# A gMLP v projection computed token-major instead of feature-major

## The diff under test

The v stage keeps its eight 512 KB weight loads, but each now brings 256 of the 1024 input rows and 512 of the 1024 columns. A chunk of 128 tokens of h is stationary and 512 weight columns move: 30 matmuls for each load. Five PSUM banks hold the five token chunks, for four loads at a time, so v comes out with tokens on the partitions. ScalarE applies gelu straight into v_tok, five times after every fourth load. The state units and the last transposes of x are put at new places between the chunks.

```diff
-A_STEPS = (2, 5, 8)
+V_ORDER = [(0, 2, "x", 5), (1, 0, "a", 0), (1, 3, "a", 1), (1, 4, "x", 6), (2, 0, "a", 2), (2, 1, "x", 7),
+           (2, 2, "a", 3), (2, 4, "a", 4)] + \
+          [(3 + n // 3, 2 * (n % 3), "a", 5 + n) for n in range(12)] + \
+          [(7, c, "a", 17 + n) for n, c in enumerate((0, 1, 3, 4))]
...
+    def v_bank(L, c):
+        if c == 2:
+            return X[1][:, :]
+        return acc_of(L * N_TILES + T_V - 2 + c // 3)[:, c % 3, :]
...
+        def v_unit(L, i, hook):
+            T0, t = L * N_TILES, L * N_TILES + T_V + i
+            pe.wait_ge(w_split, t + 1)
+            w3 = [w[:, t % 2, :].rearrange("p (j k f) -> p k j f", j=4, k=2) for w in (w_hi, w_lo)]
+            for c in range(NCH):
+                if i == 0 and c in (0, 3):
+                    evacuated(pe, T0 + T_V - 2 + c // 3)
+                if i == 4:
+                    pe.wait_ge(v_out, 2 * NCH * L + c + 1)
+                o = v_bank(L, c).rearrange("p (j f) -> p j f", j=4)
+                tok = slice(P * c, P * (c + 1))
+                for kk in range(2):
+                    k = 2 * (i % 4) + kk
+                    for n, (x, w) in enumerate(((h_hi, 0), (h_hi, 1), (h_lo, 0))):
+                        last = mm(o, x[:, k, tok], w3[w][:, kk, :, :],
+                                  start=(k == 0 and n == 0), stop=(k == KC - 1 and n == 2))
+                if c == NCH - 1:
+                    last.then_inc(tile_done, 1)
+                elif i % 4 == 3:
+                    last.then_inc(v_mm, 1)
+                hook(c)
...
             for i in range(8):
-                def bursts(n):
-                    return lambda: a_burst(L, n)
-                hooks = [(s, bursts(3 * i + n)) for n, s in enumerate(A_STEPS) if 3 * i + n <= NU]
-                if i < 2:
-                    hooks.append((1, lambda: x_transposes(5 + 2 * i)))
-                hooks.append((6, (lambda: v_transposes(i - 1)) if i >= 1 else (lambda: x_transposes(6))))
-                tile(T0 + T_V + i, *h, hooks=hooks)
+                def v_hook(c):
+                    for what, n in at_v(i, c):
+                        if what == "x":
+                            x_transposes(L, n)
+                        else:
+                            a_burst(L, n)
+                v_unit(L, i, v_hook)
             for n in range(16):
...
-                if n == 0:
-                    hooks.append((6, lambda: v_transposes(7)))
+                if n < 2:
+                    pe.wait_ge(v_out, 2 * NCH * L + (7, 10)[n])
                 tile(T0 + T_UZ + n, *h, hooks=hooks)
...
             for i in range(8):
-                t = T0 + T_V + i
-                if i == 1:
-                    x_copy(7)
-                for n in range(3):
-                    if n == 2:
-                        v_copy(i - 1) if i >= 1 else x_copy(6)
-                    if 0 < 3 * i + n <= NU:
-                        a_copies(3 * i + n)
-                act.wait_ge(tile_done, t + 1)
-                if i >= 2:
-                    act.wait_ge(tp_ready, 16 * L + 8 + i - 1)
-                free(t, A(halves(c_buf[i % 2]), acc_of(t)[:, :, 0:HALF], ACT.Gelu_apprx_tanh))
+                for c in range(NCH):
+                    if i % 4 == 3:
+                        if c == NCH - 1:
+                            act.wait_ge(tile_done, T0 + T_V + i + 1)
+                        else:
+                            act.wait_ge(v_mm, 8 * L + 4 * (i // 4) + c + 1)
+                        A(v_tok[:, c, 512 * (i // 4):512 * (i // 4 + 1)], v_bank(L, c), ACT.Gelu_apprx_tanh)\
+                            .then_inc(v_out, 1)
+                    for what, n in at_v(i, c):
+                        if what == "x":
+                            x_copy(n)
+                        else:
+                            a_copies(n)
```

More of the change, by code:

```diff
@@ L58, with turn, at_v @@
 JOBS_LATER = [(0, 2, 0), (0, 2, 1)] + [(1, q, h) for q in range(3) for h in (0, 1)]
+def turn(t):
+    return t - 8 * (t // N_TILES + (t % N_TILES >= T_V + 8))
+def at_v(unit, chunk):
+    return [(what, n) for u, c, what, n in V_ORDER if (u, c) == (unit, chunk)]
 def order_uz():
@@ L221, in build @@
     tp_ready, tp_out, ln_ready = sem("tp_ready"), sem("tp_out"), sem("ln_ready")
+    v_mm, v_out = sem("v_mm"), sem("v_out")
     bt_mm, bt_ready, xw_ready, s_mm, s_out = sem("bt_mm"), sem("bt_ready"), sem("xw_ready"), sem("s_mm"), sem("s_out")
@@ L253, in evacuated @@
     def evacuated(eng, t):
-        eng.wait_ge(acc_free[t % 2], t // 2 + 1)
+        eng.wait_ge(acc_free[t % 2], turn(t) // 2 + 1)
+    def v_bank(L, c):
+        if c == 2:
+            return X[1][:, :]
+        return acc_of(L * N_TILES + T_V - 2 + c // 3)[:, c % 3, :]
     def halves(buf):
@@ L264, in _, with weight @@
     def _(sp):
-        def weight(t, slot):
-            sp.dma_start(w_st[:, slot, :], wts[t, :, :]).then_inc(w_landed[slot], 16)
+        def weight(t):
+            slot, n = t % 2, t % N_TILES - T_V
+            if 0 <= n < 8:
+                t0, cols = t - n % 4 - (n - n % 4) + 4 * (n // 4), slice(256 * (n % 4), 256 * (n % 4 + 1))
+                sp.dma_start(w_st[:, slot, :].rearrange("p (j c) -> p j c", j=4),
+                             wts[t0:t0 + 4, :, cols].rearrange("j p c -> p j c")).then_inc(w_landed[slot], 16)
+            else:
+                sp.dma_start(w_st[:, slot, :], wts[t, :, :]).then_inc(w_landed[slot], 16)
         def ada(n):
@@ L288, in _ @@
             if n in (7, 11):
[L289 to L302, removed]
-            sp.wait_ge(w_split, t - 1)
-            weight(t, t % 2)
-            if n == 0:
-                sp.wait_ge(sp_used, 8)
-            ada(n)
-        stream(82, DEPTH * N_TILES)
+                weight(n // 11)
+        for t in range(2, DEPTH * N_TILES):
+            sp.wait_ge(w_split, t - 1)
+            weight(t)
+            n = t - T_S5 - 1
+            if 0 <= n < 4 * len(JOBS_LATER):
+                if n == 0:
+                    sp.wait_ge(sp_used, 8)
+                ada(n)
         for k in range(KC):
@@ L364, in tile @@
             if t >= 2:
-                pe.wait_ge(acc_free[t % 2], t // 2)
+                pe.wait_ge(acc_free[t % 2], turn(t) // 2)
             a, s = acc_of(t), t % 2
@@ L428, in stat_bc, with x_transposes @@
             last.then_inc(rbc_ready, 1)
-        def transposes(src, n):
+        def x_transposes(L, j):
+            n = 8 * L + j
+            pe.wait_ge(conv_done, NCONV * L + 9 + j)
+            if j == 0:
+                pe.wait_ge(cum_ready, L + 1)
             if n > 0:
                 pe.wait_ge(tp_out, n)
+            if j == 6:
+                pe.wait_ge(bt_ready, NU * L + 2)
+            if j == 7:
+                pe.wait_ge(bt_ready, NU * L + 3)
             for c in range(NCH):
-                last = nc.tensor.transpose(xcols((X[0], X[1]), c), src(c), ident[:, :])
+                o = X[2][:, P:2 * P] if c == 0 else X[0][:, P * (c - 1):P * c]
+                off = chunk_off(c)
+                last = nc.tensor.transpose(o, xo[:, j % 2, off:off + P], ident[:, :])
             last.then_inc(tp_ready, 1)
@@ L473, in a_burst @@
                 c, g = A_UNITS[a]
-                if c == 0:
-                    pe.wait_ge(tp_out, 16 * L + 2 * (g + 1))
+                if a <= 4:
+                    pe.wait_ge(tp_out, 8 * L + (6, 6, 7, 8, 8)[a])
                 off = chunk_off(c)
@@ L490, in b_burst @@
                     pe.wait_ge(scan_done, L + 1)
-                    pe.wait_ge(tp_out, 16 * (L + 1))
+                    pe.wait_ge(v_out, 2 * NCH * (L + 1))
                 off = chunk_off(c)
@@ L563, in _ @@
             tile(T0, *h, ready=(hhi_ready, h_ready, L))
[L564 to L572, removed]
             for i in range(NCONV):
-                tile(T0 + T_CONV + i, *h, hooks=[(2, lambda: x_transposes(i - 11))] if i >= 11 else [])
+                tile(T0 + T_CONV + i, *h, hooks=[(2, lambda: x_transposes(L, i - 11))] if i >= 11 else [])
                 if i == 2:
@@ L660, in square @@
             A(c_buf[2 + k % 2][:, :], src, ACT.Square).then_inc(sq_ready, 1)
[L662 to L666, removed]
         act.wait_ge(c_in, 16)
@@ L736, in x_copy @@
             def x_copy(j):
-                tp_copy(x_tok[:, :, P * j:P * (j + 1)], 16 * L + j)
-            def v_copy(j):
-                tp_copy(v_tok[:, :, P * j:P * (j + 1)], 16 * L + 8 + j)
+                dst = x_tok[:, :, P * j:P * (j + 1)]
+                act.wait_ge(tp_ready, 8 * L + j + 1)
+                A(dst[:, 1:NCH, :], X[0][:, :].rearrange("p (c n) -> p c n", n=P), ACT.Copy)
+                A(dst[:, 0, :], X[2][:, P:2 * P], ACT.Copy).then_inc(tp_out, 1)
             for i in range(NCONV + 1):
@@ L773, in _ @@
                     A(ex[:, :, :, :], ex[:, :, :, :], ACT.Exp).then_inc(ex_ready, 1)
-                if i == NCONV:
-                    x_copy(5)
-                    a_copies(0)
                 if i >= 1:
@@ L809, in load_cum @@
```

(9 more changed lines are left out.)

## The program it belongs to

```python
proj = h @ w_in
xbc_raw, z_m, dt_raw, u_raw, v_raw, z_g, gl_m, gl_g = jnp.split(
    proj, _split_points(IN_SIZES), axis=-1)
y_m, h_fin = _ssd_branch(xbc_raw, dt_raw, z_m, h0, ...)     # conv, chunked scan, gated norm
y_g = _gmlp_branch(u_raw, v_raw, z_g, ln_w, ln_b, w_sp, b_sp)

def _gmlp_branch(u_raw, v_raw, z, ln_w, ln_b, w_sp, b_sp):
    u = jax.nn.gelu(u_raw)
    v = layer_norm(jax.nn.gelu(v_raw), ln_w, ln_b)          # over the 1024 features
    vg = v.reshape(bsz, l // GMLP_CHUNK, GMLP_CHUNK, N_GROUPS_GMLP, GMLP_GROUP_DIM)
    s = jnp.einsum('gts,bnsgc->bntgc', w_sp, vg) + b_sp.T[None, None, :, :, None]
    return u * s.reshape(bsz, l, D_GMLP) * jax.nn.silu(z)
```

## Where the time went without the edit

| what | value |
|---|---|
| median of three runs | 1675.49 us (1673.02 to 1678.88) |
| profiled execution's span | 1675.7 us |
| TensorE matmul busy | 1539.2 us (92%) |
| VectorE, ScalarE, GpSimd busy | 1115.6 us (67%), 457.9 us (27%), 672.1 us (40%) |
| v stage of the first layer | about 196.8 to 279.7 us |
| TensorE's wait for gm (L512) in the uz stage | 3.3 us in the first layer, 3.5 us in the second |
| VectorE busy from 320 to 340, 380 to 400, 400 to 420, 420 to 440 us | 19.79, 19.72, 19.37, 19.73 us |
| TensorE matmul busy in the same four stretches | 13.87, 17.75, 16.99, 18.95 us |

### Profiler output for the unedited kernel

How to read it: one execution, slowest core, us unless ns; L and a number is a source line. 1 busy time by engine, 2 the same in 40 slices (tenths; PEclk the granted TensorE clock), 3 DMA queues, 4 the chain that set the end, 5 groups by cost and what they waited for, 6 DMA issues and landing times. The chain is left out here.

```text
span 1675.7 us, 25325 instructions
## 1 busy us (share of the span) xinstructions
PE 1539.2 (92%) x9950; PEld 1478.4 (88%) x9950; DVE 1115.6 (67%) x1604; ACT 457.9 (27%) x950; POOL 672.1 (40%) x369
## 2 busy tenths in 40 slices
PE   6798999888899999998978989988889999999996
PEld 1788989788899999998968988878889999999996
DVE  5798946889946788889357987479897561111143
ACT  2311242565513200001123223335644230000020
POOL 2344435222234455554533533333233245555551
PEclk9899999889989999999988989989989899999998
DMA  8112221433321544433122213233333132222212
GB/s 317 39 51 65 70 89 57 139 94 95 101 70 58 189 151 151 137 142 125 63 101 63 66 51 96 68 95 109 103 97 101 51 113 76 76 76 76 76 63 76
DMA packets 81453, 160.74 MB, mean 96 GB/s; under 512 B 6658, under 2 KB 49794, under 8 KB 80836
## 3 DMA queue, kind: packets, MB, share of 16 engines
q1 hardware_dynamic: 35088, 123.92, 22.1%
q10 hardware_dynamic: 46260, 35.31, 7.0%
HBM read 151.70 MB, written 7.50 MB: 95 GB/s over the span
## 5 line engine op out<-in xcount | busy, mean ns | idle before, releaser
L339 POOL CAST w_hi<-w_st 128x1024 fp32r<-128x1024 f32 x178 | 205.9, 1157 | 960.7 <-PE acc L373 516.0
L373 PE MATMUL acc<-h_hi,w_hi 128*128 128x320 f32 x2336 | 562.8, 323 | 7.7 <-ACT h_hi L893 4.0
L373 PE MATMUL acc<-h_lo,w_hi 128*128 128x320 f32 x2336 | 544.7, 315 | 7.9 <-DVE h_lo L1017 4.4
L373 PE MATMUL acc<-h_hi,w_lo 128*128 128x320 f32 x2336 | 544.6, 315 | 0.0
L343 POOL TENSOR_TENSOR w_lo<-w_st,w_hi 128x1024 fp32r<-128x1024 f32 x178 | 464.2, 2608 | 14.3
L373 PEld LDWEIGHTS acc<-h_hi,w_hi 128*128 128x128 f32 x2336 | 400.2, 195 | 17.5 <-issue 11.4
L373 PEld LDWEIGHTS acc<-h_lo,w_hi 128*128 128x128 f32 x2336 | 400.8, 193 | 11.5 <-DVE h_lo L1017 7.4
L373 PEld LDWEIGHTS acc<-h_hi,w_lo 128*128 128x128 f32 x2336 | 403.6, 194 | 0.0
L1105 DVE SCALAR_TENSOR_TENSOR cv<-raw,convw_sb,cv 128x642 f32<-128x642 f32 x128 | 141.0, 1102 | 4.5
L934 DVE SCALAR_TENSOR_TENSOR ada_acc<-ada_st,sc,ada_acc 128x512 f32<-128x512 f32 x112 | 133.4, 1231 | 2.2
L885 ACT ACTIVATE c_buf<-acc 128x640 f32<-128x640 f32 x32 | 22.6, 705 | 392.6 <-PE acc L373 392.6
(11 more groups left out here) (181 smaller groups left out, 1918.0 us busy)
## 6 DMA issues: line engine op xcount, KB each, us to landing
w_st<-in_wts SPq DMA_DIRECT2D x178, 512.0 KB, 3.5
cum_bc<-cum_dram ACTq DMA_DIRECT2D x80, 256.0 KB, 4.6
ada_st<-in_wada SPq DMA_DIRECT2D x33, 512.0 KB, 3.5
ada_pre<-in_wada SPq DMA_DIRECT2D x15, 512.0 KB, 9.5
xr<-in_xT SPq DMA_DIRECT2D x1, 2560.0 KB, 12.0
xr<-in_xT ACTq DMA_DIRECT2D x1, 2560.0 KB, 13.3
x_mid<-xr ACTq DMA_DIRECT2D x1, 2560.0 KB, 8.6
xr<-x_mid ACTq DMA_DIRECT2D x1, 2560.0 KB, 9.0
```

Source lines behind the costliest of these rows:

```text
L339: nc.gpsimd.tensor_copy(w_hi[:, slot, :], w_st[:, slot, :]).then_inc(s_pool, 1)
L373: last = mm(a[:, hf, 0:HALF], w[:, s, cols], x[:, k, hf * HALF:(hf + 1) * HALF], start=(k == 0 and n == 0), stop=(k == KC - 1 and n == 2))
```

## Measured

About level: a run takes 0.42% more time than it did.

After the change the kernel takes 1681.70 us (median of four runs, 1680.39 to 1682.59), against 1674.26 us before (median of four, 1672.98 to 1678.88). The ratio is 1.0042, 95% interval 1.0025 to 1.0059: slower by 0.4%, about 7 us. The profiled execution after took 1680.39 us and its span is 1678.7 us.

A forecast was written before the change was run, and what follows sets the result against it. VectorE's scan was taken to set when the next stage can run; starting about 1 us earlier and lasting 3 us less, it gives 4 us a layer, 8 in all: 1667 us, range 1659 to 1676.

The forecast's parts named there:

- the wait 3.1 earlier: V stage: TensorE's wait of about 3.1 us for VectorE's xo should go, bringing the last state unit that much earlier.
- The scan starts about 1 us earlier: V stage, each layer: later last state unit (5 us) against fewer transposes (3.3), no xo wait (3.1), later v copy (0.5).
- A 512-column matmul takes about 227 ns: V stage: if 14 ns stay per matmul, a tile takes 6.8 us instead of 7.1, saving 2 us a layer.
- ScalarE's work ahead of the last state: End of the v stage: ScalarE's v copy ahead of the last state moves it about 0.5 us later.
- The scan gets about 3 us shorter: VectorE's scan, each layer: about 1.5 GpSimd weight splits instead of 3 fall into its 22.9 us, 3 us less.
- The two together give 4 us a layer: Earlier scan start (about 1 us) plus shorter scan (3 us) give 4 us a layer, 8 in all.
- TensorE's wait for gm grows to about 9 us: Second burst of the stage after v: TensorE's wait for gm, behind the scan, grows from 3.3 to about 9 us.
- Most of what TensorE saves in the v stage isn't on the path: V stage: of naively 9 us a layer saved, most is hidden, as TensorE then waits for gm behind the scan.
- The savings of about 19 us: V stage, both layers: naive sum of faster matmuls, v transposes left out and the xo wait gone, 9 us a layer.
- The strongest way to slower: State units hit gelu and xw in the last tile: scan 4 us later, lower clock, near 1683 us; slower 0.08.

## Looking back

### Why the prediction was wrong

**The outcome.** The forecast was 1667 us, faster by 8; the kernel became slower by about 7 us (1681.70 against 1674.26 us, ratio 1.0042). The main cause is one place in ScalarE's order. The change moved ScalarE's copy of the sixth x transpose from ahead of the tanh of the last conv tile to behind it, and made TensorE's first state unit wait for this copy, as both use X[2]. ScalarE sat idle for 11.4 us in front of that tanh, the last 8 of them with the copy's input ready, and TensorE stood still for 6.0 us in the first layer and 6.1 us in the second. Behind each wait it ran at 0.50 of its clock for some microseconds. With that copy and the one of the first transposed B alone put back ahead of the tanh the kernel took 1665.94 us, 15.8 us less, and the scan started 7.3 and 8.6 us earlier. So the rest of the change does make the kernel faster, by 9.6 us against the 1675.54 us that the kernel before took beside it.

**The step that failed.** It was the start of the scan: "the wait 3.1 earlier" and, summed up, "The scan starts about 1 us earlier". The scan over the chunk states waits for the last state unit, and any new wait of TensorE ahead of the state units was put at nothing. Moving the x transposes later was taken as a pure gain, since VectorE's xo would then be ready. That wait did go. But the step looked only at who feeds TensorE there, and not at where the copy behind the transposes had gone in ScalarE's program, nor at what the new wait of the first state unit (for six x copies instead of two) would stand behind. The two kernels show both: `x_copy(5)` is gone from the end of ScalarE's conv loop, and the wait ahead of the first state unit counts six copies. In place of 1 us earlier, the scan started 6.3 us later in the first layer and 7.4 us in the second, counted from the same weight split.

**The steps that held.** With the two copies put back, each can be read by itself:

- A 512-column matmul takes about 227 ns: measured 0.23 us from start to start.
- The scan starts about 1 us earlier: 1.1 us in both layers with the copies back. That the sum comes out is in part luck. It put ScalarE's work ahead of the last state at 0.5 us later, and from TensorE's last product to the scan's start it took 1.1 us before and 1.2 with the copies back. It left out that the old wait of 3.1 us had a slow stretch behind it, which went with it: about 3.4 us at 0.50 of the clock in the first layer, worth some 1.7 us (an estimate from the windows below, of the kernel before). It also left out 1.0 us of new waits for ScalarE's copies of B.
- The scan gets about 3 us shorter as fewer weight splits fall into it: 22.9 to 20.0 us. Two splits fell into it in place of three; the forecast had 1.5.
- The two together give 4 us a layer: the first gm came 3.9 and 4.2 us earlier with the copies back.
- TensorE's wait for gm grows to about 9 us: 8.7 us.
- Most of what TensorE saves in the v stage isn't on the path. The savings of about 19 us became 9.6 us with the copies back. When the state units were also finished one v unit earlier, which takes no work from TensorE, 6.8 us more came off (1659.10 us), and the wait for gm fell from 8.7 to 4.6 us.
- The 1667 us itself is met by the kernel with the copies back (1665.94 us), but that isn't the kernel that was asked about.

```profile
207.00:209.00 2.00, 1.99 (x9) 1.99 (x10) 1.18 (x3) 1.34 (x2) 0.00 (x0) 0.50 0.32 41
209.00:210.00 1.00, 1.00 (x5) 1.00 (x5) 0.32 (x1) 0.51 (x2) 0.00 (x0) 0.50 0.96 397
210.00:212.00 2.00, 2.00 (x13) 1.90 (x13) 0.36 (x1) 0.86 (x4) 0.74 (x1) 0.89 1.02 390
```

The columns are start:end, length, busy us and count of TensorE's matmuls, its weight loads, VectorE, ScalarE and GpSimd, then TensorE's clock, the DMA share and GB/s.

**The strongest way to slower** that the prediction named gave 1683 us, near the measured time, but by another way, so the nearness is luck. It had the state units collide with gelu in the last v tile and start the scan 4 us later. The trace shows waits of 0.4 and 0.5 us for ScalarE's copy of B there and near the second unit, not 4 us. Of its second half, the lower clock, the runs show about 1.3 and 2.5 us, in the v stage behind the new wait: the scan's start moved by 7.3 and 8.6 us when waits of 6.0 and 6.1 us were taken away.

**What stays open.** With v's transposes and their copies left out of the kernel before, the scan starts 3.2 us earlier in both layers, but only the first layer keeps it (2.9 us; the second 0.5 us), and the kernel takes 1672.64 us, ratio 0.9979. In the second layer the lead goes where VectorE's gdt operations (part of every output unit) meet weight splits that they had missed before (four of them take 4.10 us in place of 1.13). So how much of an earlier scan a layer keeps depends on where the splits then fall, which the prediction had no term for; no run moved the splits alone. The two profiles' spans differ by only 3.0 us where the medians differ by 7.4, so not all of the measured difference can be followed in them line by line.

### What to carry to other kernels

When a producer's step moves, follow its consumer's instruction in that engine's own order: an engine that works in order makes a moved copy wait for whatever now stands ahead of it, here 6 us of TensorE for a copy of 0.8 us. Where two engines meet at a scan or another serial piece, price a change by when that piece starts and ends, not by the busy time saved in front of it. And a wait costs more than its length where TensorE's clock falls with it, here 1.3 and 2.5 us more on 6.0 and 6.1.

### What the runs showed of the hardware

A wait of 6.0 us on TensorE was followed by a granted clock of 0.50, and 512-column matmuls then started 0.42 us apart instead of 0.23. The Trainium skill, page "TensorE: Matmul & The Clock Gate", section "What's actually happening", knows two clocks, 1.2 GHz for a cold and 2.4 GHz for a busy array; the 0.50 and 1.00 of these windows agree. How long the slow stretch lasts differed by a factor of about two between the layers (about 1.3 and 2.5 us lost behind equal waits).

VectorE's scan operations with two inputs took 1.22 us alone and up to 3.32 us while GpSimd split weights. An example stands in the kernel after the change (GpSimd's split and its next one, then VectorE at the time of the first):

```profile
285.89 3.27 POOL L360 TENSOR_TENSOR w_lo<-w_st,w_hi 128x1024 fp32r<-128x1024 f32 x1
302.32 1.04 POOL L356 CAST w_hi<-w_st 128x1024 fp32r<-128x1024 f32 x1 [13.17 <-PE acc L390]
```

```profile
286.92 3.31 DVE L1179 TENSOR_TENSOR states<-states,scan_tmp 128x1024 f32<-128x1024 f32 x1
```

GpSimd then stood idle for 13.17 us, which the trace puts down to TensorE, which stood still for gm. So a TensorE that stands still also makes VectorE faster: its standstill stops the splits, and the same scan took 20.0 instead of 22.9 us. The Trainium skill, page "GPSIMD Engine Reference", section "1. Specifications", says that GpSimd's SBUF interfaces are shared with VectorE and contend with instructions that have two SBUF inputs, and the trace agrees. The same overlap is the likely reason why the last conv tile's four tap operations took 3.66 us before and 6.45 us after: no split ran from 204 to 207 us before, and one did after (2.95 us of GpSimd's work from 204 to 210 us), as TensorE no longer waited there.
